# Second pair of value units: halves or whole units at the start of a hybrid attention block

## The chip, the cores and the metric

The kernel runs on one core of one Trainium2 chip. The metric is the time of one execution in device microseconds (us); the time of a kernel is the median of its runs. Engines are named as in the profile: PE is TensorE's matrix multiplication, PEld its loading of weights (the operand that stays in the array), DVE is VectorE, ACT is ScalarE, POOL is GpSimd, SP is SyncE, which here only starts transfers (DMAs). SPq and ACTq are the queues of SP and ACT from which DMAs are issued.

## The reference, cut to what matters

One layer over 256 tokens of width 2048, in float32. The input projection is the part that matters here: `h = rms_norm(x, norm_gain)`, `proj = einsum('btd,de->bte', h, w_in)`, and `w_in` has 9296 columns: queries, keys, values and gates of two groups of eight heads, then the indexer's queries (1024 columns), its one key (64) and its head weights (16).

```python
qa, ka, va, ga, qb, kb, vb, gb, qi, ki, wi = jnp.split(proj, offsets, axis=-1)
out_a = chunked_relpos_attention(heads(qa, H_A), heads(ka, H_A), heads(va, H_A), rel_bias[l])
out_b = dsa_sparse_attention(heads(qb, H_B), heads(kb, H_B), heads(vb, H_B), qi..., ki, wi, slopes)
y = jnp.concatenate([out_a * silu(ga), out_b * silu(gb)], axis=-1)
x = x + jnp.einsum('bte,ed->btd', y, w_out[l])
return rms_norm(x, final_gain)
```

The contraction runs over 2048 rows of `w_in`. The change touches only the first columns that are projected: half of the values of each group of heads (512 columns of `va` and 512 of `vb`), with the indexer's 80 narrow columns beside the latter.

## The kernel before, in words

**Precision.** Every float32 operand of a projection is written as the sum of two numbers of TensorE's fast float32 type: `hi`, the rounded value, and `lo`, what is left. ACT makes `hi` by a copy with rounding, DVE makes `lo` by a subtraction, and PE runs three products for each: hi by hi, hi by lo and lo by hi. Activations go through the same (`a_hi` by ACT in `a_part`, L723, and `a_lo` by DVE in `a_part`, L1040).

**Blocks and units.** The weights are read in blocks of 512 columns. A block is 16 slices of 128 rows, and two slices make a unit (512 KB), of which a block has eight. A unit passes through one of four slots of a ring (`RING = 4`, `raw_slots`, `hi_slots`, `lo_slots`): SP issues its load, ACT rounds it, DVE subtracts, PE multiplies. `lo_done` counts units that DVE has finished, and SP waits on it before it loads into the slot again; `mm_done` counts units that PE has finished, and ACT waits on it before it rounds into the slot again.

**The first sixteen units.** The first two blocks run together, so that PE has enough to do for each arriving slice of `x`. `STARTS` (L53) gives the order: plain unit (512 columns of `va`), broad unit (512 columns of `vb` and 80 narrow ones, 592 in all), in turn for u = 0 to 3, then the rest. Position p in this list has slot p % 4. A plain slice takes PE 6 matmuls of 512 columns (three products for two halves of the tokens, L481), a broad slice 12 of 320 and 272 columns (L489, L491).

**Halves.** The first `2 * HALVED` positions are not handled as whole units. With `HALVED = 2` these are p = 0 to 3: the first pair (p = 0 and 1, slices k = 0 and 1 of `x`) and the second pair (p = 2 and 3, slices k = 2 and 3). Each of the four units is loaded as two DMAs of 256 KB (L326, L329), rounded by two ACT instructions (L739, L744), subtracted by two DVE instructions (L1053, L1057), with waits of its own for each half, and PE takes them slice by slice (L495 to L510): plain slice k, broad slice k, plain slice k + 1, broad slice k + 1. Here PE starts the first product of a slice once its `hi` is there and waits for `lo` only before the last. ACT's order is a_part(k), hi of the plain half, hi of the broad half; DVE's is the same with lo.

**Whole units.** From p = 2 * HALVED on, the loops over `STARTS` of each engine take over. SP (L332): wait for `lo_done >= p - 3`, then for a plain unit its load (L336) and the next two slices of `x` (L338, from L318), for a broad one the narrow columns (L340, from L312) and the load (L341). ACT (L751): for a plain unit wait for the two slices of `x`, two a_part (L724), then hi of the unit (L695); for a broad one hi (L703). DVE (L1074): two a_part (L1045) and lo (L995), or lo (L1065). PE (L512 to L521): waits for the `a_lo` of both slices and for `lo_done >= p + 1`, so for the whole unit including its lo, and then runs all its products.

**After the start.** Twenty more blocks go through the same ring in loops: indexer queries, queries and keys of the second group, values, queries, keys and gates, then four blocks of `w_out`, with the attention's steps interleaved. They are the same in both kernels. The end is a short serial part: last residual sum, final norm, and the store of the output.

Of the kernel before, what the change touches and what calls it, by code (L numbers as in the profile page):

```python
# [47 lines left out]
UNITS = KT // UK  # L48
RING = 4
PAIRED = 4  # L50
HALVED = 2
PLAIN, BROAD = 0, 1
STARTS = ([(kind, u) for u in range(PAIRED) for kind in (PLAIN, BROAD)] +  # L53
          [(kind, u) for kind in (PLAIN, BROAD) for u in range(PAIRED, UNITS)])
# [4 lines left out]
def hybrid_block(nc, xT, x, norm_gain, w_blocks, w_narrow, rel_bias, wo_blocks, final_gain, out):  # L59
# [7 lines left out]
    with ExitStack() as ctx:  # L67
# [6 lines left out]
        def sem(name):  # L74
            return ctx.enter_context(nc.semaphore(name))
# [80 lines left out]
        lo_done = sem("lo_done")  # L156
        mm_done = sem("mm_done")
        xT0_landed = sem("xT0_landed")
        half_landed = [sem(f"half_landed{p}") for p in range(2 * HALVED)]
        xT_landed = [sem(f"xT_landed{c}") for c in range(UNITS)]  # L160
# [121 lines left out]
        def narrow_loads(p):  # L282

            return sum(kind == BROAD and q % RING == p % RING for q, (kind, _) in enumerate(STARTS[:p + 1]))
# [14 lines left out]
        @block.sync  # L299
        def _(sp):  # L300
            def load(u, src):
                sp.dma_start(w_raw[:, u % RING, :], src).then_inc(w_landed[u % RING], 16)


            def load_features(u, rows):
                half, j = u // 4, u % 4
                c = (j % 2) * CB + half * T
                sp.dma_start(w_raw[:, u % RING, :].rearrange("p (q c) -> p q c", q=4),
                             rows[:, 4 * (j // 2):4 * (j // 2) + 4, c:c + T]).then_inc(w_landed[u % RING], 16)

            def load_narrow(p, u):
                sp.dma_start(raw_wide[:, p % RING, :, CB:WIDE],  # L312
                             w_narrow[:, u * UK * NARROW:(u + 1) * UK * NARROW].rearrange("p (k c) -> p k c", k=UK)
                             ).then_inc(nw_landed[p % RING], 16)

            def load_xT(u):
                k = slice(UK * u, UK * u + UK)
                sp.dma_start(xT_land[:, k, :], xT[:, k, :]).then_inc(xT_landed[u], 16)  # L318

            for u in range(HALVED):  # L320
                for kk in range(UK):
                    c = slice(kk * CB, kk * CB + CB)
                    landed = half_landed if kk == 0 else w_landed
                    if u == 0 and kk == 1:
                        sp.dma_start(xT_land[:, 1, :], xT[:, 1, :]).then_inc(xT_landed[0], 16)
                    sp.dma_start(w_raw[:, 2 * u, c], w_blocks[VA_FIRST, u, :, c]).then_inc(landed[2 * u], 16)  # L326
                    if kk == 0:
                        load_narrow(2 * u + 1, u)
                    sp.dma_start(raw_wide[:, 2 * u + 1, kk, 0:CB],  # L329
                                 w_blocks[ROW_VB, u, :, c]).then_inc(landed[2 * u + 1], 16)  # L330
                load_xT(u + 1)
            for p, (kind, u) in enumerate(STARTS):  # L332
                if p >= 2 * HALVED:
                    sp.wait_ge(lo_done, p - RING + 1)
                    if kind == PLAIN:
                        load(p, w_blocks[VA_FIRST, u, :, :])  # L336
                        if u + 1 < UNITS:
                            load_xT(u + 1)  # L338
                    else:
                        load_narrow(p, u)  # L340
                        sp.dma_start(raw_wide[:, p % RING, :, 0:CB],  # L341
                                     w_blocks[ROW_VB, u, :, :].rearrange("p (k c) -> p k c", k=UK)
                                     ).then_inc(w_landed[p % RING], 16)

            def feature_block(g, row):
                for u in range(UNITS):
                    sp.wait_ge(lo_done, g * UNITS + (u - RING + 1))
                    load_features(u, w_blocks[ds(row, 1), :, :, :].rearrange("o u p c -> p (o u) c"))

            def token_block(g, row):  # L350
                for u in range(UNITS):
                    sp.wait_ge(lo_done, g * UNITS + (u - RING + 1))
                    load(u, w_blocks[ds(row, 1), u, :, :].rearrange("o p c -> (o p) c"))

            with sp.Fori(G_QI, G_VB) as g:
                feature_block(g, g - G_QI)
            with sp.Fori(G_VB, G_VA) as g:
                token_block(g, g - (G_VB - ROW_VB - 1))
            token_block(G_VA, ROW_VA)
            with sp.Fori(G_QKA, G_OUT) as g:  # L360
                feature_block(g, g)
            with sp.Fori(G_OUT, G_END) as g:
                for u in range(UNITS):
                    sp.wait_ge(lo_done, g * UNITS + (u - RING + 1))
                    load(u, wo_blocks[ds(g - G_OUT, 1), u, :, :].rearrange("o p c -> (o p) c"))

            for n, (m, c) in enumerate(VECTOR_PARTS):
                sp.wait_ge(vector_scaled, n + 1)
                sp.dma_start(out[m * P:m * P + P, c], z_gain[:, m, c]).then_inc(out_landed, 16)

            sp.wait_ge(out_landed, 16 * (len(VECTOR_PARTS) + 1))
# [54 lines left out]
        def _(pe):  # L426
# [67 lines left out]

            for u in range(HALVED):  # L495
                for kk in range(UK):
# [15 lines left out]
            for p, (kind, u) in enumerate(STARTS):  # L512
                if p >= 2 * HALVED:
                    a_pass = (plain_pass, broad_pass)[kind]
# [172 lines left out]
        def _(act):  # L687
# [9 lines left out]
            def split_hi_wide(p):  # L697

                s = p % RING
                act.wait_ge(w_landed[s], 16 * (p // RING + 1))  # L700
                act.wait_ge(nw_landed[s], 16 * narrow_loads(p))
                act.wait_ge(mm_done, p - RING + 1)
                nc.scalar.activation(hi_wide[:, s, :, 0:WIDE], raw_wide[:, s, :, :], ACT.Copy).then_inc(hi_done, 1)  # L703

            def block_out(g, dst):
# [21 lines left out]

            for u in range(HALVED):
                for kk in range(UK):
# [21 lines left out]
            for p, (kind, u) in enumerate(STARTS):  # L751
                if p >= 2 * HALVED:
                    if kind == PLAIN:
                        act.wait_ge(xT_landed[u], 16)
                        for k in range(UK * u, UK * u + UK):
                            a_part(k)
                        split_hi(0, p)
                    else:
                        split_hi_wide(p)
                    for v in SQUARES.get(p, ()):  # L760
                        square_x(v)
                if p == len(STARTS) - 2:
                    nc.scalar.preload_act_table(ACT.Sqrt)
# [775 lines left out]
```

## Time and profile before

| | |
|---|---|
| median of 3 runs | 528.06 us (527.35 to 528.13) |
| the profiled execution | 527.96 us |
| its span, first to last instruction | 525.8 us |
| around the span | 2.16 us |
| TensorE clock granted, mean over the span | 0.997 |
| PE busy | 517.1 us, 98% |
| PE's weight load, DVE, ACT busy | 453.3, 367.2, 273.6 us |

The page of the profile gives one execution. Busy times overlap, since engines run beside each other. The record of a matmul lasts from its start to the modelled end of its way through the array, so records of consecutive matmuls overlap, and the pace of PE is read from start to start. "Idle before" in a row is the time in which the engine had nothing to run, with the name of what released it.

### The profile page before, as it was taken

How to read it: one execution, taken by the hardware profiler on the slowest of the kernel's cores; microseconds unless marked ns; L12 is line 12 of the kernel's file. 1: busy time of each engine (PE TensorE's matmuls, PEld its weight loads, DVE VectorE, ACT ScalarE, POOL GpSimd, SP SyncE). 2: the span in 40 equal slices, each digit the busy share in tenths (PEclk: the TensorE clock that was granted, in tenths of full speed). 3: DMA queues.
4: the chain of work that ended last, by engine and by line, in shares of the span. 5: the costliest groups of instructions: out<-in, count | busy, mean ns of one | idle time of the engine just before them, and what ended most of it. 6: DMA issues, size and time to landing. Idle time of an engine off the chain costs nothing.

```text
span 525.8 us, 8278 instructions
## 1 busy us (share of the span) xinstructions
PE 517.1 (98%) x2912; PEld 453.3 (86%) x2912; DVE 367.2 (70%) x555; ACT 273.6 (52%) x403; POOL 30.4 (6%) x47
## 2 busy tenths in 40 slices
PE   8999999999999999999999999999999999999994
PEld 6989999888888888888888888888888888888883
DVE  5898777675756787868666767586877887646454
ACT  5876455444444434445464737365555566434342
POOL 1000054040500000000000000000000000000000
PEclk9999999999999999999999999999999999999998
DMA  7983788656675566563745554645545775566614
GB/s 274 351 262 126 241 268 277 210 170 199 211 243 186 172 201 199 178 196 113 239 155 166 158 182 146 195 153 169 163 157 186 253 237 178 186 199 181 216 43 160
DMA packets 75356, 102.53 MB, mean 195 GB/s; under 512 B 5536, under 2 KB 63808, under 8 KB 75072
## 3 DMA queue, kind: packets, MB, share of 16 engines
q1 hardware_dynamic: 73744, 96.61, 57.4%
q0 software_dynamic: 1296, 5.01, 2.9%
q10 hardware_dynamic: 288, 0.52, 0.3%
q8 instruction: 19, 0.31, 0.2%
q14 instruction: 9, 0.07, 0.1%
HBM read 99.24 MB, written 2.11 MB: 193 GB/s over the span
## 4 chain that ended last, share of the span: by engine, by line
PE 98%; DMA 1%; DVE 1%; issue 0%; DVEq 0%; ACT 0%; ACTq 0%; POOLq 0%
PE acc L461 39%; PE acc L465 19%; PE acc L432 8%; PE acc L431 8%; PE acc L430 8%; PE acc L481 4%; PE acc L489 3%; PE aux L491 2%; PE aux L606 1%; PE aux L627 1%; DMA gain<-norm_gain 1%; PE aux L632 0%; PE aux L603 0%; PE aux L604 0%; PE aux L602 0%; PE aux L634 0%
## 5 line engine op out<-in xcount | busy, mean ns | idle before, releaser
L461 PE MATMUL acc<-acts,hi_slots 128*128 128x512 f32 (+1 forms) x896 | 276.9, 390 | 0.0
L995 DVE TENSOR_TENSOR lo_slots<-raw_slots,hi_slots 128x1024 fp32r<-128x1024 f32 x166 | 205.6, 1244 | 99.7 <-ACT hi_slots L695 98.9
L695 ACT ACTIVATE hi_slots<-raw_slots 128x1024 fp32r<-128x1024 f32 x166 | 175.1, 1057 | 148.5 <-PE acc L465 85.2
L465 PEld LDWEIGHTS acc<-acts,lo_slots 128*128 128x128 f32 x896 | 167.4, 188 | 34.0
L465 PE MATMUL acc<-acts,lo_slots 128*128 128x256 f32 (+1 forms) x896 | 174.1, 276 | 0.0
L461 PEld LDWEIGHTS acc<-acts,hi_slots 128*128 128x128 f32 x896 | 136.4, 189 | 0.1
L430 PE MATMUL acc<-hi_slots,acts 128*128 128x512 f32 x192 | 74.7, 389 | 0.0
L431 PE MATMUL acc<-lo_slots,acts 128*128 128x512 f32 x192 | 74.7, 389 | 0.0
L432 PE MATMUL acc<-hi_slots,acts 128*128 128x512 f32 x192 | 74.7, 389 | 0.0
L431 PEld LDWEIGHTS acc<-lo_slots,acts 128*128 128x128 f32 x192 | 36.0, 188 | 7.5
L430 PEld LDWEIGHTS acc<-hi_slots,acts 128*128 128x128 f32 x192 | 36.0, 188 | 7.5
L432 PEld LDWEIGHTS acc<-hi_slots,acts 128*128 128x128 f32 x192 | 36.0, 188 | 7.4
L718 ACT ACTIVATE low<-acc 128x512 f32<-128x512 f32 (+1 forms) x28 | 16.0, 573 | 16.7 <-PE acc L465 16.7
L481 PE MATMUL acc<-hi_slots,acts 128*128 128x512 f32 x64 | 18.0, 395 | 0.5 <-DVE acts L1038 0.4
L489 PE MATMUL acc<-hi_slots,acts 128*128 128x320 f32 x64 | 18.3, 312 | 0.1
L491 PE MATMUL aux<-hi_slots,acts 128*128 128x272 f32 x64 | 17.6, 285 | 0.0
L1024 DVE TENSOR_TENSOR qk<-acc,low 128x512 f32<-128x512 f32 (+1 forms) x16 | 11.0, 687 | 9.1 <-ACT low L718 9.1
L855 ACT ACTIVATE p<-p,neg_top,q_rate 128x256 f32<-128x256 f32 (+1 forms) x16 | 8.6, 537 | 16.0 <-DVE neg_top L1316 16.0
L422 POOL DMA_DIRECT2D qk<-x x1 | 0.5, 533 | 274.5 <-PE aux L606 274.5
L481 PEld LDWEIGHTS acc<-hi_slots,acts 128*128 128x128 f32 x64 | 11.5, 188 | 3.8 <-DVE acts L1038 1.3
L858 ACT ACTIVATE p<-p,neg_max 128x256 f32<-128x256 f32 (+1 forms) x16 | 7.1, 445 | 11.8 <-DVE neg_max L1312 11.8
L489 PEld LDWEIGHTS acc<-hi_slots,acts 128*128 128x128 f32 x64 | 12.0, 188 | 0.7 <-issue 0.5
(188 smaller groups left out, 450.1 us busy)
## 6 DMA issues: line engine op xcount, KB each, us to landing
raw_slots<-w_blocks SPq DMA_DIRECT2D x140, 512.0 KB, 4.1
raw_slots<-wo_blocks SPq DMA_DIRECT2D x32, 512.0 KB, 4.3
raw_slots<-w_blocks SPq DMA_DIRECT2D x8, 256.0 KB, 5.8
qk<-x POOLq DMA_DIRECT2D x1, 2048.0 KB, 11.9
qk<-xT SPq DMA_DIRECT2D x7, 256.0 KB, 6.0
o<-ext_dram POOLq DMA_DIRECT2D x1, 1024.0 KB, 9.0
fgain<-final_gain POOLq DMA_DIRECT2D x1, 1024.0 KB, 8.0
out<-o SPq DMA_DIRECT2D x2, 512.0 KB, 3.0
```

What stands on the lines that cost most here:

```text
L430: nc.tensor.matmul(dst, a_hi[:, k, t], hi, start=start, stop=False)
L431: nc.tensor.matmul(dst, a_hi[:, k, t], lo, start=False, stop=False)
L432: return nc.tensor.matmul(dst, a_lo[:, k, t], hi, start=False, stop=stop)
L461: nc.tensor.matmul(whole, w_hi4[:, u % RING, q, f * HD:f * HD + HD], acts[:, k, :, tokens], start=(k == 0), stop=False)
L465: last = nc.tensor.matmul(acc[:, bank:bank + n], w_lo4[:, u % RING, q, f * HD:f * HD + HD], a_hi[:, k, tokens], start=False, stop=(k == KT ...
L481: last = nc.tensor.matmul(acc[:, m * CB:m * CB + CB], a[:, k, m * P:m * P + P], w[:, p % RING, c], start=start, stop=stop)
L489: nc.tensor.matmul(acc[:, (TM + m) * CB:(TM + m) * CB + PART], a[:, k, t], w[:, p % RING, c:c + PART], start=start, stop=stop)
L491: last = nc.tensor.matmul(aux[m][:, 0:REST], a[:, k, t], w[:, p % RING, c + PART:c + WIDE], start=start, stop=stop)
L695: nc.scalar.activation(hi_slots[:, s, 0:UK * CB], w_raw[:, s, :], ACT.Copy).then_inc(hi_done, 1)
L718: nc.scalar.activation(low[:, half, :, 0:n], parts[:, :, n:2 * n], ACT.Copy).then_inc(low_out, 1)
L995: nc.vector.tensor_tensor(lo_slots[:, s, 0:UK * CB], w_raw[:, s, :], hi_slots[:, s, 0:UK * CB].bitcast(f32), ALU.subtract).then_inc(lo_don ...
L1024: nc.vector.tensor_tensor(dst, parts[:, :, 0:T], low[:, half, :, :], ALU.add).then_inc(feat_out, 1)
```

## The change

The constant `HALVED` goes from 2 to 1. The first pair of units stays in halves. The second pair (p = 2 and 3) moves into the loops over `STARTS`, on every engine. Those loops had waits for a slot to come free that make no sense for the first round of the ring (they would ask for a count of 0 or less), so two of them are left out for p < 4.

```diff
-HALVED = 2
+HALVED = 1
...
             for p, (kind, u) in enumerate(STARTS):
                 if p >= 2 * HALVED:
-                    sp.wait_ge(lo_done, p - RING + 1)
+                    if p >= RING:
+                        sp.wait_ge(lo_done, p - RING + 1)
...
                 act.wait_ge(nw_landed[s], 16 * narrow_loads(p))
-                act.wait_ge(mm_done, p - RING + 1)
+                if p >= RING:
+                    act.wait_ge(mm_done, p - RING + 1)
```

What SP issues for the second pair, in order. Before: plain k = 2, narrow, broad k = 2, plain k = 3, broad k = 3, slices 4 and 5 of `x`. After: plain whole, slices 4 and 5 of `x`, narrow, broad whole. PE's order goes from plain 2, broad 2, plain 3, broad 3 to plain 2 and 3, broad 2 and 3.

## Rows read from the trace of the kernel before

**Rows 1.** The page: span and busy time, share and instructions of each engine.
```profile
span 525.8 us, 8278 instructions
PE 517.1 (98%) x2912; PEld 453.3 (86%) x2912; DVE 367.2 (70%) x555; ACT 273.6 (52%) x403; POOL 30.4 (6%) x47
```

**Rows 2.** All waits of PE over the whole span: us in total, times, longest.
```profile
PE acc L472 <- DVE ki_bd L1033: 1.1, 1, 1.1
PE acc L481 <- DVE acts L1038: 0.4, 1, 0.4
```

**Rows 3.** The page: the chain that ended last, by engine.
```profile
PE 98%; DMA 1%; DVE 1%; issue 0%; DVEq 0%; ACT 0%; ACTq 0%; POOLq 0%
```

**Rows 4.** Timeline of PE: start us, us (xcount), first matmuls of each slice or unit.
```profile
6.32 0.73 PE L481 MATMUL acc<-lo_slots,acts 128*128 128x512 f32 x2
...
12.17 1.09 PE L481 MATMUL acc<-hi_slots,acts 128*128 128x512 f32 x4
13.10 0.62 PE L481 MATMUL acc<-lo_slots,acts 128*128 128x512 f32 x2
13.55 0.31 PE L489 MATMUL acc<-hi_slots,acts 128*128 128x320 f32 x1
...
18.21 0.62 PE L481 MATMUL acc<-hi_slots,acts 128*128 128x512 f32 x2
...
24.21 0.62 PE L481 MATMUL acc<-hi_slots,acts 128*128 128x512 f32 x2
```

**Rows 5.** Timeline of ACT, 9.5 to 17 us: start us, us, [idle before].
```profile
9.57 0.51 ACT L724 ACTIVATE acts<-qk,gain 128x256 fp32r<-128x256 f32 x1
10.22 0.64 ACT L739 ACTIVATE hi_slots<-raw_slots 128x512 fp32r<-128x512 f32 x1
11.21 0.70 ACT L744 ACTIVATE hi_slots<-raw_slots 128x592 fp32r<-128x592 f32 x1 [0.36 <-DMA raw_slots<-w_blocks]
...
13.33 0.90 ACT L724 ACTIVATE acts<-qk,gain 128x256 fp32r<-128x256 f32 x2
14.48 1.07 ACT L695 ACTIVATE hi_slots<-raw_slots 128x1024 fp32r<-128x1024 f32 x1 [0.25 <-DMA raw_slots<-w_blocks]
16.66 1.20 ACT L703 ACTIVATE hi_slots<-raw_slots 128x1184 fp32r<-128x1184 f32 x1 [1.11 <-DMA raw_slots<-w_blocks]
```

**Rows 6.** Timeline of DVE, up to 19 us.
```profile
5.58 0.68 DVE L1053 TENSOR_TENSOR lo_slots<-raw_slots,hi_slots 128x512 fp32r<-128x512 f32 x1
...
10.89 0.69 DVE L1053 TENSOR_TENSOR lo_slots<-raw_slots,hi_slots 128x512 fp32r<-128x512 f32 x1
...
15.58 1.23 DVE L995 TENSOR_TENSOR lo_slots<-raw_slots,hi_slots 128x1024 fp32r<-128x1024 f32 x1 [0.38 <-ACT hi_slots L695]
17.88 1.39 DVE L1065 TENSOR_TENSOR lo_slots<-raw_slots,hi_slots 128x1184 fp32r<-128x1184 f32 x1 [1.08 <-ACT hi_slots L703]
```

**Rows 7.** Timeline of SP's queue, second pair and p = 4.
```profile
4.07 0.43 SPq L326 DMA_DIRECT2D raw_slots<-w_blocks  x1
...
7.02 0.45 SPq L318 DMA_DIRECT2D qk<-xT  x1
9.70 0.33 SPq L302 DMA_DIRECT2D raw_slots<-w_blocks  x1
```

**Rows 8.** Stretches: length, busy of PE, PEld, DVE, ACT, POOL, clock, DMA share, GB/s.
```profile
9.60:13.10 3.50, 3.50 (x22) 3.12 (x20) 3.08 (x7) 3.00 (x7) 0.00 (x0) 1.00 1.05 413
519.00:520.00 1.00, 0.00 (x0) 0.00 (x0) 0.93 (x5) 0.60 (x2) 0.00 (x0) 1.00 0.67 258
521.00:522.00 1.00, 0.00 (x0) 0.00 (x0) 1.00 (x3) 0.64 (x1) 0.00 (x0) 1.00 0.05 17
522.00:526.00 4.00, 0.00 (x0) 0.00 (x0) 0.12 (x1) 0.00 (x0) 0.00 (x0) 0.62 0.69 258
```

**Rows 9.** DMA issues of windows at 4.0 and 7.0 us: size, us from issue to landing.
```profile
raw_slots<-w_blocks SPq DMA_DIRECT2D x1, 256.0 KB, 6.1
...
qk<-xT SPq DMA_DIRECT2D x1, 256.0 KB, 6.1
```

## The prediction

> **What bounds the kernel now.** I read the page first: PE is busy for 517.1 of 525.8 us, and the chain that ended last lies on PE for 98% [rows 1, 3]. A busy PE need not be a PE without gaps, so the list of PE's waits comes next, and it is short: 1.1 us before the warm-up matmuls and 0.4 us before the first real one [rows 2]. After 5.2 us no wait of PE is recorded at all. Two small holes that the list leaves out lie in the first pair; they are ahead of the stretch that changes. What the reader is to see: from about 9 us to the last matmul PE is an unbroken stream, so whatever delays that stream once delays the end by the same amount, and whatever relieves ACT, DVE, SP or the DMA queue is worth nothing by itself.
>
> So the question is when PE can start the second pair. Now it starts slice k = 2 at 12.17 us, because it is done with the first pair then: hi of that half was made at 10.22 to 10.86 us [rows 5] and its lo at 10.89 to 11.58 us [rows 6], 0.6 us early. That 0.6 us is all the cover there is for a coarser step.
>
> **The change part by part.** *PE's own work* stays the same: two plain slices and two broad ones, in another order. From start to start the pair takes 18.21 - 12.17 = 6.04 us in halves, and the next pair, in whole units, 24.21 - 18.21 = 6.00 us [rows 4]. So 0.04 us are gained by fewer switches between banks.
>
> *The plain unit's landing.* Before, the half of k = 2 is issued at 4.07 us and lands 6.1 us later [rows 7, 9], and ACT takes it at 10.22 us. The queue is what it waits for: between 9.6 and 13.1 us the DMA engines are busy throughout and move 413 GB/s [rows 8]. The whole unit starts at the same place in the queue but must have another 256 KB through. Two ways to size that: 262 KB (262,144 bytes) at 413 GB/s are 0.63 us; or from the trace, the next half (broad k = 2) was taken by ACT at 11.21 us, as soon as it landed, with the 80 KB of narrow columns ahead of it, which at 413 GB/s are 0.20 us, so 11.21 - 0.20 = 11.01 us, 0.79 us after 10.22. I take 0.65 us, near the rate, because rows of longer runs of bytes should not be slower and the second figure may hold gaps between small transfers. So ACT could start hi at 10.87 us; between 10.7 and 11.0 us is what these two and a little more allow.
>
> *ACT.* It must now make a_part(2) and a_part(3) first. They start at 9.57 us as before, and a pair of them takes 0.90 us [rows 5], so ACT is free at about 10.4 us: the landing at 10.87 us comes last. Hi of the whole takes 1.07 us [rows 5], so 11.94 us.
>
> *DVE.* a_part(2) and a_part(3) end before that. Lo follows at 11.97 us (0.03 us after, as 14.48 + 1.07 is followed by 15.58 [rows 5, 6]) and takes 1.23 us [rows 6]: 13.20 us. DVE's halves (0.69 us each) would be 1.38 us, so whole is 0.15 us shorter in work; but PE needs both slices' lo before its first product, since the loop over whole units waits for the unit, where the halves let it start on one slice.
>
> *PE.* It starts about 0.05 us after lo (the first lo ended at 5.58 + 0.68 = 6.26 us and was used at 6.32 us [rows 4, 6]): 13.25 us against 12.17 us, which is 1.08 us late. After a stall the first matmul isn't prepared behind another; in rows 4 two matmuls after a stall at 6.32 us take 0.73 us, and 0.62 us in the stream at 13.10 us, so 0.11 us more. Sum: 1.08 + 0.11 - 0.04 = 1.15 us, of which I take **1.1 us**, since a landing a little sooner is as likely as one a little later.
>
> *The broad unit.* Its load now stands behind 256 KB of x (slices 4 and 5), which before came last and landed at 7.02 + 6.1 = 13.1 us [rows 7, 9]. The bytes up to there are the same, so now the broad unit lands at about 13.1 us. Hi takes 1.20 us and lo 1.39 us [rows 5, 6], with 0.05 us for handovers: 15.74 us. PE needs it when it is through with the plain unit, 13.25 + 0.11 + 2.76 = 16.12 us (2.76 us being two plain slices at 13.55 - 12.17 = 1.38 us each [rows 4]). So there is cover of 0.4 us, and its cost is nothing; without the cover each us of lateness would be a us at the end.
>
> *SP's queue and the ring.* SP issues five DMAs for the second pair instead of seven, all before 7 us, and then waits for lo_done >= 1 as before, at 9.70 us [rows 7]. The load of p = 4 is not moved and lands for 14.48 us [rows 5]. ACT is then still at hi of p = 3 (13.15 to 14.35 us) and two a_part (0.90 us), so hi of p = 4 runs from about 15.2 to 16.3 us instead of from 14.48 us, and DVE's lo to about 17.8 us; PE wants it at 18.21 + 1.1 = 19.3 us. The load of p = 6 waits for lo of p = 2, 13.20 us, some 0.5 us sooner than now; that of p = 7 for lo of p = 3, 15.74 us, 1.3 us later than now. PE wants p = 7 after the plain unit that now starts at 24.21 us [rows 4], at about 24.2 + 2.8 + 1.1 = 28.1 us; from SP's issue at 15.8 us to there are 12 us, so the delay is covered. The waits left out (slots free in the first round) cost and hid nothing.
>
> *What it is worth at the end.* PE's stream is without a gap from there on, so the 1.1 us stay to the end. Nothing downstream gives it back, since no wait of PE is recorded that would shrink.
>
> The profiled execution is 527.96 us, 0.10 us under the median of 528.06 us; the sum is 527.96 + 1.1 = 529.06 us, or 529.2 us against the median.
>
> **A rule of the skill against the row.** The rate that I take is the 413 GB/s of this stretch [rows 8]. The Trainium skill, "DMA: Bandwidth & Descriptors", section Specifications, limits one core's reads from HBM to about 358 GB/s. By that figure, as an estimate, the further 262,144 bytes would take 0.73 us and not 0.65, and the sum would be 1.2 us. The trace is above the limit in this stretch, so the measurement decides.
>
> **Rivals.** *Not slower: the plain unit lands early enough.* The place is ACT's start on hi of p = 2. If the unit, as one transfer, were there as soon as ACT is free (10.4 us), PE would start at 10.4 + 1.07 + 0.03 + 1.23 + 0.05 = 12.78 us, and the delay would be 0.61 + 0.11 - 0.04 = 0.7 us, so 528.8 us. This is a floor: ACT's and DVE's own work after a_part doesn't get shorter. A measurement of this kernel can tell about 0.2%, 1.06 us, from no change; the point from which this decides is ACT's start at about 10.8 us, 0.1 us before my forecast. For it: longer runs of bytes (4 KB instead of 2 KB a row) may be served faster. Against: the queue is full in either form [rows 8]. Nothing in this mechanism makes the kernel faster.
>
> *Two stalls: the broad unit lands late too.* If hi of p = 3 starts later than about 13.5 us, PE waits again. The cover is 0.4 us. By the worse sizing above (0.79 us for each 256 KB), x's 256 KB, the narrow columns and the broad unit take 3 x 0.79 + 0.20 = 2.57 us from a landing at 11.0 us, so 13.6 us, and PE would wait 0.1 us again; one more 256 KB at that price, if the queue served another transfer first, makes it 0.9 us. Together with the first stall about 2 us: 530.1 us.
>
> *The clock falls in the gap.* PE would stand still for 1 us. If the granted clock went from 2.4 to 1.2 GHz for the plain unit, its 2.76 us would be doubled: 529.2 + 2.8 = 532.0 us. Against it: PE has no work at all from 519 us on, yet the clock is still full from 521 to 522 us, and falls only in the stretch behind it [rows 8].
>
> *The change doesn't reach PE.* PE would have to be allowed to start on half of the unit as before. The loop's wait for lo_done >= p + 1 excludes it, and what is left would be the 0.04 us: 528.0 us. Or the stream has hidden slack later that takes the delay back; rows 2 speak against it.
>
> **How the numbers follow.** One stall of 0.9 to 1.4 us, my forecast: 0.62. The floor's neighbourhood, 0.6 to 0.9 us: 0.20. Two stalls: 0.12. The clock: 0.01. No effect or a gain: 0.05. Around each lies the scatter of the medians (527.35 to 528.13 us in three runs), some 0.4 us to either side, which at a forecast so near the bound of 1.06 us decides the sign much of the time. Of the forecast's 0.62 I give 0.41 to slower by over 0.2% and 0.21 to within; of the floor's 0.20, 0.02 to slower, 0.17 to within and 0.01 to faster; two stalls and the clock, 0.13, are slower; of the last 0.05, 0.02 within and 0.03 faster. That makes slower 0.56, within 0.40, faster 0.04. The range goes from the floor less the scatter, 528.4 us, to two stalls with it, 530.5 us.
>
> **What would show it.** In the profile after: one new wait of PE, at L481 for DVE's lo_slots of L995, of about 1 us at 12.3 us; hi of the first whole unit (L695) starting at 10.8 to 10.9 us with an idle time before it put down to the DMA; its lo ending at 13.2 us; the first broad whole hi (L703) at about 13.1 us and no second wait of PE; the first matmul of p = 4 at 19.3 us instead of 18.21; the last residual (L1489) 1.1 us later; clock 0.997 as before. A hi of p = 2 before 10.6 us, a second wait of PE, or a last matmul that isn't later by what the wait at 12 us is would make it wrong.

## The result, and the profile after

The changed kernel takes 529.09 us (median of 13 runs, 528.38 to 529.72) beside 527.72 us for the kernel before (13 runs, 527.35 to 528.13): a ratio of 1.0024 with a 95% interval of 1.0016 to 1.0032, so 1.3 us (0.8 to 1.7 us) slower by the ratio; the medians lie 1.4 us apart. The forecast was 529.2 us.

The page's busy line has hardly moved from [rows 1]. ACT and DVE have two instructions fewer each:

```profile
span 527.0 us, 8270 instructions
PE 516.7 (98%) x2912; PEld 453.4 (86%) x2912; DVE 367.6 (70%) x553; ACT 273.3 (52%) x401; POOL 31.0 (6%) x47
```

All waits of PE over the span, against [rows 2]. Line numbers have moved by up to two; L482 is L481 of before, L997 is DVE's lo of a whole plain unit:

```profile
PE acc L482 <- DVE acts L1040: 1.2, 1, 1.2
PE acc L473 <- DVE ki_bd L1035: 1.1, 1, 1.1
PE acc L482 <- DVE lo_slots L997: 1.0, 1, 1.0
```

The third row is new. The first, PE's wait before its first real matmul, was 0.4 us before and is 1.2 us in this execution; it must not be added, because the first pair is paced by its landings. ACT takes the second plain half of that pair at 8.29 us here and at 8.31 us before, and PE is at the same place afterwards.

Timeline of ACT, to be held against [rows 5] (L726 is a_part, L696 and L705 are hi of a plain and a broad unit):

```profile
8.29 0.64 ACT L741 ACTIVATE hi_slots<-raw_slots 128x512 fp32r<-128x512 f32 x1 [1.03 <-DMA raw_slots<-w_blocks]
8.94 0.70 ACT L746 ACTIVATE hi_slots<-raw_slots 128x592 fp32r<-128x592 f32 x1
9.58 0.91 ACT L726 ACTIVATE acts<-qk,gain 128x256 fp32r<-128x256 f32 x2
10.86 1.06 ACT L696 ACTIVATE hi_slots<-raw_slots 128x1024 fp32r<-128x1024 f32 x1 [0.37 <-DMA raw_slots<-w_blocks]
13.12 1.19 ACT L705 ACTIVATE hi_slots<-raw_slots 128x1184 fp32r<-128x1184 f32 x1 [1.20 <-DMA raw_slots<-w_blocks]
14.22 0.89 ACT L726 ACTIVATE acts<-qk,gain 128x256 fp32r<-128x256 f32 x2
15.02 1.05 ACT L696 ACTIVATE hi_slots<-raw_slots 128x1024 fp32r<-128x1024 f32 x1
```

Timeline of DVE, against [rows 6]:

```profile
11.95 1.23 DVE L997 TENSOR_TENSOR lo_slots<-raw_slots,hi_slots 128x1024 fp32r<-128x1024 f32 x1 [0.71 <-ACT hi_slots L696]
14.35 1.39 DVE L1067 TENSOR_TENSOR lo_slots<-raw_slots,hi_slots 128x1184 fp32r<-128x1184 f32 x1 [1.17 <-ACT hi_slots L705]
```

Timeline of PE, against [rows 4]; in order: start of p = 2, start of p = 3, start of p = 4, last matmul of the kernel:

```profile
13.32 0.70 PE L482 MATMUL acc<-hi_slots,acts 128*128 128x512 f32 x2 [1.00 <-DVE lo_slots L997]
...
16.17 0.30 PE L490 MATMUL acc<-hi_slots,acts 128*128 128x320 f32 x1
...
19.41 0.62 PE L482 MATMUL acc<-hi_slots,acts 128*128 128x512 f32 x2
...
519.58 0.39 PE L433 MATMUL acc<-hi_slots,acts 128*128 128x512 f32 x1
```

The reader is to see one chain and one sum. The whole unit lands for 10.86 us; hi runs to 11.92, lo to 13.18, PE starts at 13.32 us instead of 12.17. Position 4 starts at 19.41 us and not at 18.21: 1.20 us later. The last matmul before was this one:

```profile
518.38 0.39 PE L432 MATMUL acc<-hi_slots,acts 128*128 128x512 f32 x1
```

It is 1.20 us later after, and the span is 1.2 us longer (527.0 against 525.8). Nothing of the delay was given back in 500 us, and nothing was added. The experiments below bear this out: in all fourteen profiled executions of this case the last matmul starts 500.15 to 500.18 us after the first matmul of p = 4, whatever happened ahead of it. So the place of p = 4 on the time axis tells the whole effect of an edit on a profiled execution. The clock's mean is 0.996 and was 0.997.

The chain that ended last shows the same from behind. Between 4 and 13.3 us it runs over things that it did not touch before there, where it lay on PE:

```profile
4.08 6.75 DMA raw_slots<-w_blocks
10.83 0.02 issue
10.86 1.07 ACT hi_slots L696
11.93 0.02 issue
11.95 1.24 DVE lo_slots L997
13.19 0.14 issue
13.32 3.01 PE acc L482 x12
```

### The profile page after: what moved, and what is told of

The parts are those of the page before. It is cut to its first block, busy times and chain, and to the rows that moved or that the text cites. A ratio compares the mean times of both kernels' runs of the same rounds, so it can differ in the third digit from the quotient of the medians.

```text
span 527.0 us, 8270 instructions
## 1 busy us (share of the span) xinstructions
PE 516.7 (98%) x2912; PEld 453.4 (86%) x2912; DVE 367.6 (70%) x553; ACT 273.3 (52%) x401; POOL 31.0 (6%) x47
## 4 chain that ended last, share of the span: by engine, by line
PE 96%; DMA 1%; DVE 1%; SPq 1%; ACT 0%; issue 0%; DVEq 0%; ACTq 0%
PE acc L462 38%; PE acc L466 19%; PE acc L432 8%; PE acc L431 8%; PE acc L433 8%; PE acc L482 4%; PE acc L490 2%; PE aux L492 2%; DMA raw_slots<-w_blocks 1%; PE aux L607 1%; PE aux L628 1%; PE aux L633 0%; PE aux L604 0%; PE aux L635 0%; PE aux L605 0%; PE aux L603 0%
## 5 line engine op out<-in xcount | busy, mean ns | idle before, releaser
L997 DVE TENSOR_TENSOR lo_slots<-raw_slots,hi_slots 128x1024 fp32r<-128x1024 f32 x167 | 206.7, 1243 | 99.9 <-ACT hi_slots L696 98.9
L696 ACT ACTIVATE hi_slots<-raw_slots 128x1024 fp32r<-128x1024 f32 x167 | 176.2, 1058 | 148.5 <-PE acc L466 84.3
L433 PEld LDWEIGHTS acc<-hi_slots,acts 128*128 128x128 f32 x192 | 36.0, 188 | 7.5
L431 PEld LDWEIGHTS acc<-hi_slots,acts 128*128 128x128 f32 x192 | 36.0, 188 | 7.5
L482 PE MATMUL acc<-hi_slots,acts 128*128 128x512 f32 x64 | 18.1, 394 | 2.2 <-DVE acts L1040 1.2
L490 PE MATMUL acc<-hi_slots,acts 128*128 128x320 f32 x64 | 18.3, 311 | 0.0
L482 PEld LDWEIGHTS acc<-hi_slots,acts 128*128 128x128 f32 x64 | 11.5, 188 | 5.4 <-DVE acts L1040 1.9
L1067 DVE TENSOR_TENSOR lo_slots<-raw_slots,hi_slots 128x1184 fp32r<-128x1184 f32 x7 | 9.7, 1392 | 4.4 <-ACT hi_slots L705 4.4
## 6 DMA issues: line engine op xcount, KB each, us to landing
qk<-x POOLq DMA_DIRECT2D x1, 2048.0 KB, 10.8
```

The costliest lines, as they stand in the source:

```text
L431: nc.tensor.matmul(dst, a_hi[:, k, t], hi, start=start, stop=False)
L433: return nc.tensor.matmul(dst, a_lo[:, k, t], hi, start=False, stop=stop)
L482: last = nc.tensor.matmul(acc[:, m * CB:m * CB + CB], a[:, k, m * P:m * P + P], w[:, p % RING, c], start=start, stop=stop)
L490: nc.tensor.matmul(acc[:, (TM + m) * CB:(TM + m) * CB + PART], a[:, k, t], w[:, p % RING, c:c + PART], start=start, stop=stop)
L696: nc.scalar.activation(hi_slots[:, s, 0:UK * CB], w_raw[:, s, :], ACT.Copy).then_inc(hi_done, 1)
L997: nc.vector.tensor_tensor(lo_slots[:, s, 0:UK * CB], w_raw[:, s, :], hi_slots[:, s, 0:UK * CB].bitcast(f32), ALU.subtract).then_inc(lo_don ...
```

## The experiments

Three theories. **A**: the cost is that PE must wait for lo of the whole first unit, whose landing, hi and lo now lie one behind the other on the path; the broad unit behind it is just covered. **B**: the cost lies in the coarser or reordered loads themselves. **C**: it lies elsewhere (ring, clock). All variants ran beside the kernel before on the same chip; ratios are against it.

**Take away the wait, keep everything whole.** PE's loop over whole units, for p < RING (hi_first_both) or for p = 2 alone (hi_first_plain):

```diff
-                    pe.wait_ge(lo_done, p + 1)
-                    for k in range(UK * u, UK * u + UK):
-                        a_pass(p, k, a_hi, hi_slots)
-                        a_pass(p, k, a_hi, lo_slots)
-                        last = a_pass(p, k, a_lo, hi_slots, stop=(k == KT - 1))
+                    ks = range(UK * u, UK * u + UK)
+                    pe.wait_ge(hi_done, p + 1)
+                    for k in ks:
+                        a_pass(p, k, a_hi, hi_slots)
+                        a_pass(p, k, a_lo, hi_slots)
+                    pe.wait_ge(lo_done, p + 1)
+                    for k in ks:
+                        last = a_pass(p, k, a_hi, lo_slots)
```

> Units p = 2 and 3 stay whole in load, hi and lo, but PE runs the products that need only hi (8 of 12 matmuls of the plain unit, 16 of 24 of the broad one) before it waits for lo. Theory A (the cost is PE's wait for lo of the first whole unit, nothing else): hi of p = 2 is done at 11.9 us, before PE is through with the first pair at 12.2 us; lo at 13.2 us, before it is wanted at 12.2 + 8 x 0.23 = 14.0 us. Broad: wanted at 15.0 us, hi at 14.3 us, lo at 15.7 us and wanted at 15.0 + 2.1 = 17.1 us. So no wait of PE after the first pair, first matmul of p = 4 at 18.2 us, and the time of the kernel before, 1.00 of it (0 +- 0.3 us), 1.2 to 1.3 us under the changed kernel. Theory B (it is the coarser load and its order that cost): loads are those of the changed kernel, so 1.2 to 1.3 us over before.

Measured: 527.72 us against 527.85, ratio 0.9999 (0.9988 to 1.0010). PE's waits are down to the warm-up's:

```profile
PE acc L473 <- DVE ki_bd L1045: 1.1, 1, 1.1
```

and its stream, from the timeline, has no gap: the hi products of p = 2, its lo products, and p = 4 at 18.07 us.

```profile
12.06 2.01 PE L482 MATMUL acc<-hi_slots,acts 128*128 128x512 f32 x8
13.91 1.08 PE L482 MATMUL acc<-lo_slots,acts 128*128 128x512 f32 x4
...
18.07 0.62 PE L482 MATMUL acc<-hi_slots,acts 128*128 128x512 f32 x2
```

The loads, hi and lo are those of the changed kernel, and the whole loss is gone. B and C fall with this one run for the 1.2 us: the loads, the ring and the clock don't cost it by themselves. The landing stays a link of A's chain, as x_ahead will show.

> Only p = 2 has the products with hi first; p = 3 waits for its lo before all, as in the changed kernel. Theory A with its second cover: the stall at 12.2 us goes, so PE wants the broad unit at 12.2 + 2.8 = 15.0 us, but its lo is done at 15.7 us. The stall moves there: 15.8 - 15.0 = 0.8 us, with 0.1 us of start, so 0.8 to 0.9 us over before. If the cover of the broad unit was real and not only lent by the first stall: 0. Theory B: 1.2 to 1.3 us over before.

Measured: 529.20 us, ratio 1.0024 (1.0014 to 1.0033), which is 0.7 to 1.7 us over before. The stall moved as foretold, to the broad unit (L490, DVE's L1077). These are all waits of PE in the profiled execution:

```profile
PE acc L473 <- DVE ki_bd L1045: 1.1, 1, 1.1
PE acc L482 <- ACT hi_slots L751: 1.0, 1, 1.0
PE acc L490 <- DVE lo_slots L1077: 0.8, 1, 0.8
PE acc L482 <- DVE acts L1050: 0.3, 1, 0.3
```

From p = 2 at 12.78 us to p = 4 at 19.79 us PE takes 7.01 us, 1.0 us more than the 6.00 us of an unbroken pair [rows 4]; expected were 0.8 to 0.9. The second row, the wait for hi of the first pair's second half (L751), is no effect of the edit: all landings came late in this execution, that half for 8.91 us instead of 8.3 us. So the 0.4 us of cover that the prediction gave the broad unit was lent by the first stall.

```profile
12.78 2.02 PE L482 MATMUL acc<-hi_slots,acts 128*128 128x512 f32 x8
14.63 1.08 PE L482 MATMUL acc<-lo_slots,acts 128*128 128x512 f32 x4
...
19.79 0.63 PE L482 MATMUL acc<-hi_slots,acts 128*128 128x512 f32 x2
```

**The same, with x out of the broad unit's way** (slices 4 and 5 issued behind the broad load):

```diff
                         load(p, w_blocks[VA_FIRST, u, :, :])
-                        if u + 1 < UNITS:
+                        if p > 2 and u + 1 < UNITS:
                             load_xT(u + 1)
...
                                      ).then_inc(w_landed[p % RING], 16)
+                        if p == 3:
+                            load_xT(u + 1)
```

> Only p = 2 with the products that need hi first, as in hi_first_plain, and slices 4 and 5 of x issued behind the broad unit. If what stopped PE in hi_first_plain was the broad unit's landing behind x (cover used up once the first stall is gone): it lands 0.6 us sooner, lo at 15.1 us and not 15.7 us, wanted at 15.0 us, so 0.2 us over before in place of 1.0 us. If not: the time of hi_first_plain.

Measured: 528.06 us against 527.95, ratio 1.0001 (0.9992 to 1.0010). ACT takes the broad unit 1.53 us after the plain one, where it was 2.20 us in hi_first_plain (11.50 to 13.70 us):

```profile
11.32 1.06 ACT L708 ACTIVATE hi_slots<-raw_slots 128x1024 fp32r<-128x1024 f32 x1 [0.42 <-DMA raw_slots<-w_blocks]
12.85 1.20 ACT L717 ACTIVATE hi_slots<-raw_slots 128x1184 fp32r<-128x1184 f32 x1 [0.47 <-DMA raw_slots<-w_blocks]
```

Most of that second stall was therefore the broad unit's landing behind 256 KB of x. A rest of it is left that the list of waits leaves out. From p = 2 to p = 4 PE takes 6.38 us, 0.38 us more than the 6.00 us of an unbroken pair, where the expectation had 0.2 us: lo of the broad unit ends at 15.46 us and PE starts on it at 15.61 us. The times don't resolve so little; their interval goes from 0.4 us under before to 0.5 us over it.

```profile
12.55 2.07 PE L484 MATMUL acc<-hi_slots,acts 128*128 128x512 f32 x8
...
18.93 0.63 PE L484 MATMUL acc<-hi_slots,acts 128*128 128x512 f32 x2
```

> hi_first_both with slices 4 and 5 of x behind the broad unit: no wait of PE after the first pair in either, so 0 +- 0.3 us against before. It can't beat before by more than the 0.04 us of fewer switches, since before has no wait there either; a gain beyond 0.3 us would mean that late landings cost before something in its median run.

Measured: 527.87 us, ratio 1.0001 (0.9992 to 1.0010). Both edits together don't beat before; in the profiled execution PE goes from p = 2 to p = 4 in 6.00 us, without a gap.

**More on the landing.** x_ahead issues the same 256 KB ahead of the plain unit:

```diff
                     if kind == PLAIN:
+                        if p == 2:
+                            load_xT(u + 1)
                         load(p, w_blocks[VA_FIRST, u, :, :])
-                        if u + 1 < UNITS:
+                        if p > 2 and u + 1 < UNITS:
```

> The changed kernel with the 256 KB of slices 4 and 5 of x issued ahead of the plain unit of the second pair, not behind it. Theory A with the landing on the path: the unit lands 0.63 to 0.68 us later, so hi starts at 11.5 us, PE at 14.0 us; 1.9 us over before, 0.65 us over the changed kernel, us for us. The broad unit lands as before at 13.1 us and stays covered. If ACT and DVE and not the landing set the start: no change against the changed kernel.

Measured: 529.72 us, 1.87 us over before by the medians, ratio 1.0037 (1.0024 to 1.0050), which is 1.3 to 2.6 us; there are only five runs. In the profiled execution the first pair lands 0.4 us earlier than in the changed kernel's, so the step is read from one landing to the next. Both ends are places where ACT waited for a DMA: from hi of the first pair's second plain half (7.85 us) to hi of the whole unit (11.13 us) it is 3.28 us, and in the changed kernel 2.57 us (8.29 to 10.86 us): 0.71 us more, a little above the 0.63 to 0.68 us expected. From p = 2 (13.60 us) to p = 4 (19.68 us) PE takes 6.08 us, as in the changed kernel, so the broad unit stayed covered.

```profile
7.85 0.64 ACT L743 ACTIVATE hi_slots<-raw_slots 128x512 fp32r<-128x512 f32 x1 [0.21 <-DMA raw_slots<-w_blocks]
...
9.12 0.91 ACT L728 ACTIVATE acts<-qk,gain 128x256 fp32r<-128x256 f32 x2
11.13 1.06 ACT L698 ACTIVATE hi_slots<-raw_slots 128x1024 fp32r<-128x1024 f32 x1 [1.11 <-DMA raw_slots<-w_blocks]
```

half_loads loads as before and handles whole; in SP's first loop, and in ACT's:

```diff
-            for u in range(HALVED):
+            for u in range(HALVED + 1):
...
+                        if p < RING:
+                            act.wait_ge(half_landed[p], 16)
```

> Loads of the second pair in halves, in the order of the kernel before; hi, lo and products whole as in the changed kernel. Theory A: the second half of the plain unit lands behind the narrow columns and half of the broad unit, at 11.8 us and not 10.8, so hi from 11.9 us, lo to 14.2 us, PE from 14.4 us: 2.2 us over before, 1.0 us over the changed kernel. Theory B (the coarser load costs): loads are those of before, so the time is that of before.

Measured: 530.62 us, 2.8 us over before by the medians, ratio 1.0053 (1.0039 to 1.0067). Read in the same way, ACT's hi of the unit comes 3.55 us after that of the first pair's second plain half (8.58 to 12.13 us), 0.98 us more than in the changed kernel, as expected; the medians give some more (1.5 us against the changed kernel, by six runs).

whole_loads is its mirror image, the kernel before with the second pair's loads whole (x behind them), hi, lo and products in halves:

```diff
-            for u in range(HALVED):
+            for u in range(1):
...
-                    landed = (half_landed, w_landed)[kk]
+                    landed = (half_landed, w_landed)[kk] if u == 0 else w_landed
```

> The kernel before (hi, lo and products in halves) with the second pair loaded as whole units: plain, narrow, broad, and slices 4 and 5 of x behind them. Theory A (PE's demand for the whole unit's lo costs, not the form of the load): plain lands at 10.8 us, its first half's hi is done at 11.5 us and lo at 12.2 us, wanted at 12.2 and 13.1 us; the broad unit lands at 12.5 us, its first hi done at 13.2 us, wanted at 13.5 us. No wait of PE: time of before, 0 +- 0.3 us. Theory B (coarser loads cost 1.2 us): 1.2 us over before.

Measured: 528.04 us against 527.95, ratio 1.0005 (0.9996 to 1.0014), and no wait of PE after the first pair. PE goes from p = 2 to p = 4 in 6.04 us, exactly as before:

```profile
12.07 1.09 PE L484 MATMUL acc<-hi_slots,acts 128*128 128x512 f32 x4
...
18.11 0.62 PE L484 MATMUL acc<-hi_slots,acts 128*128 128x512 f32 x2
```

Whole loads cost nothing that can be told here, and B's 1.2 us lie outside the interval. A unit that is handled whole wants to be loaded whole: halves interleaved with another unit only bring its last byte later.

**Halve only lo.**

```diff
+                        if p == 2:
+                            dve.wait_ge(hi_done, p + 1)
+                            for kk, done in ((0, half_lo), (1, lo_done)):
+                                nc.vector.tensor_tensor(w_lo[:, p, kk, :], ...)
...
-                    pe.wait_ge(lo_done, p + 1)
+                    pe.wait_ge(*((half_lo, 3) if p == 2 else (lo_done, p + 1)))
```

> The changed kernel, in which only DVE's lo of the unit p = 2 comes as two instructions of 512 columns and PE waits for the first before slice 2 and for the second before slice 3. Theory A: PE starts one half lo after hi, 11.93 + 0.03 + 0.69 + 0.15 = 12.8 us and not 13.3 us, so 0.5 us of the 1.2 to 1.3 us are given back; it then wants the broad unit at 15.6 us and its lo is done at 15.7 us, which takes 0.1 to 0.2 us back. 0.8 to 0.9 us over before. If hi and the landing alone cost: no change.

Measured: 529.01 us, ratio 1.0023 (1.0014 to 1.0033): the forecast gain of 0.3 to 0.5 us against the changed kernel isn't resolved by the times. The profiled execution (530.63 us) had its slices of x 2 us late, but distances within it can be read. From ACT's hi of the unit (12.63 us) to PE's start (14.56 us) it is 1.93 us, against 13.32 - 10.86 = 2.46 us in the changed kernel: 0.53 us sooner, as expected. From there to p = 4 it is 6.42 us, not 6.09, so the broad unit takes 0.33 us back: its lo ended at 17.51 us, and PE started on it at 17.66 us.

```profile
14.56 0.70 PE L482 MATMUL acc<-hi_slots,acts 128*128 128x512 f32 x2
...
20.98 0.63 PE L482 MATMUL acc<-hi_slots,acts 128*128 128x512 f32 x2
```

**Is the order of x part of the cost?** The changed kernel with x behind the broad unit, twice, each beside the changed kernel itself:

> The changed kernel with slices 4 and 5 of x issued behind the broad unit, as in the kernel before, not ahead of it. Theory A: the broad unit lands 0.6 us sooner, but it was covered, so no change against the changed kernel: 1.2 to 1.4 us over before. If the moved 256 KB were part of the cost: up to 0.6 us less than that.

> The changed kernel unaltered, on the chip of the three others and beside the same runs of before: 1.2 to 1.4 us over before. Its scatter is to be compared as well: if the landing sets PE's start in it, its runs scatter as the landings do, while before PE's own stream cuts off the early side.

Measured: x_behind 528.73 us, ratio 1.0014 (1.0005 to 1.0023); after_again 529.02 us, 1.0028 (1.0017 to 1.0038). The two differ by 0.3 us, so the pair was run a second time:

> The same kernel as x_behind, beside a third set of runs of the changed kernel: its 0.8 us over before stood against 1.1 us. Theory A says that the order of x costs nothing while the broad unit is covered: both 1.2 us over before within 0.2 us. If x directly behind the plain unit delays that unit's landing, or if the cover fails in part of the runs: 0.3 us less than the changed kernel again.

> The changed kernel unaltered, for comparison with x_behind_again on the same chip: 1.1 to 1.4 us over before.

Measured: x_behind_again 528.92 us, 1.0019 (1.0008 to 1.0029); after_third 529.04 us, 1.0020 (1.0009 to 1.0032). Over both, x_behind has a median of 528.90 us (22 runs) and the changed kernel, with its first runs, 529.08 us (31 runs). The profiles show neither of the two ways in which the order of x could cost. There is no second stall: from p = 2 to p = 4 it is 6.04 and 6.08 us in the two of x_behind, and 6.09, 6.04 and 6.04 us in the three of the changed kernel. And the plain unit doesn't land sooner: from the first pair's second plain half to it ACT takes 2.60 us in x_behind_again, and 2.57 and 2.63 us in the changed kernel's first and third trace (3.00 us in after_again). The intervals of the four ratios overlap. A share of 0 to 0.3 us for the order of x stays open.

The expectation on scatter didn't come out clearly: the middle half of the changed kernel's runs spans 0.6 us (31 runs), that of the runs of before beside them and the others 0.5 us (93 runs).

## Why the prediction was right, and one term of it not

- *PE is an unbroken stream, so a delay stays.* Shown: 1.20 us at p = 4, 1.20 us at the last matmul.
- *The landing.* ACT's start on hi was put at 10.87 us and is 10.86 us. That it fits to 0.01 us is luck: in the changed kernel's other two traces it is 10.80 and 10.61 us. The sizing holds without the luck: from issue to landing it is 6.75 us for the whole unit against 6.1 us for the half, so 0.65 us for another 256 KB, the smaller of the two sizings; the larger would have been 0.14 us late. That the landing and not ACT's own work set the start is shown by x_ahead, which passed it on us for us.
- *The rate.* The changed kernel moves 405 GB/s from 9.6 to 13.1 us, near the 413 GB/s that the forecast took. The limit of about 358 GB/s that the Trainium skill gives ("DMA: Bandwidth & Descriptors", Specifications) would, as an estimate, have put the landing 0.08 us later than the 0.65 us taken; the trace stands above that limit in both kernels.
- *hi, lo.* Lo was to end at 13.20 us and ends at 13.18 us.
- *Handover to PE.* The term that was mis-sized: 0.05 us was taken from a short stall, 0.14 us was measured (13.18 to 13.32 us). The first pair of matmuls took 0.70 us, 0.08 us and not 0.11 us more than in the stream. Start to p = 4 took 6.09 us against 6.04 us, so the saving by fewer switches is hidden in the restart. The sum of 1.15 us became 1.20 us; rounding it down to 1.1 us went the wrong way.
- *The total.* That 529.2 us stands so close to 529.09 us is in part luck. The delay was put at 1.1 us, and the runs give 1.3 us by the ratio; the median of before, on which it was added, was 528.06 us in three runs and is 527.72 us in thirteen. The two errors pull against each other.
- *The broad unit covered.* hi at 13.12 us (13.1 foretold), lo to 15.74 us (15.74), PE at p = 3 at 16.17 us with no wait. Right as the kernel stands; hi_first_plain shows that the cover exists only behind the first stall.
- *The ring.* p = 4's hi started at 15.02 us, foretold 15.2, with no effect on PE. The count of transfers in the prediction is wrong: for the second pair SP issues four instead of six, not five instead of seven. Nothing in the sum rests on it.
- *Rivals.* The floor of 0.7 us would have needed a landing before 10.8 us, which did not come in this execution. In after_third it did, a little: ACT starts hi at 10.61 us, PE at 13.08 us, and p = 4 at 19.12 us, still 0.91 us later than before. There was one stall, not two. The clock did not fall: 1.00 was granted from 12.2 to 13.3 us and from 13.3 to 16.2 us, its higher level, and two matmuls behind the restart take 0.63 us, as in the stream before. "Not reaching PE" is out by the new wait.

The bound of 0.2% was 1.06 us. The measured 1.3 us lies above it, and its interval (0.16 to 0.32%) still includes it; so a chance of 0.56 against 0.40 was about as much as the sum could say.

## What to carry to other kernels

Before a step is made coarser, compare the moment when the consumer would be free with the moment when the whole piece is through every stage: the stages' times for the whole piece lie one behind the other, and only the gap that the finer version had (0.6 us here) is cover. When PE is gapless to the end, a stall of 1 us at the start costs 1 us at the end. A coarse piece need not cost anything if the consumer first takes the part that needs fewer stages (here the products with hi); it is the demand for the last stage before any work that costs. The size of the load costs only through that demand: whole_loads didn't pay for it, and x_ahead paid for every later byte. And a cover found behind a stall is no cover once the stall is mended: look for the next late piece before counting the gain.

## What had not been expected of the hardware

The landings at the start move from execution to execution. All kernels here load the first pair alike, yet ACT took its second plain half, where it had waited for the landing, at 7.50 to 8.91 us (8.31 us before, 8.91 us in hi_first_plain, 7.50 us in hi_both_x_behind). The whole plain unit was taken at 10.39 to 11.50 us in the kernels that load it whole and directly behind that pair, and at 12.63 us in the one execution of lo_halves in which slices of x came 2 us late. Much of this movement is shared: from the first of these to the second it is 2.57 to 2.64 us in six traces. But it is 3.00 us in after_again and 3.44 us in hi_both_x_behind. Distances between landings within one trace are therefore the better measure, and still not a safe one from a single trace. A single profile's wait before the first matmul (0.4 and 1.2 us here) says nothing of the change.

PE's pace at the start isn't always the same either. In half_loads and in lo_halves the first four matmuls on real data take 2.08 us, and 1.25 us in both main kernels, although the granted clock reads 1.00 from 5.0 to 8.0 us in all of them. In half_loads PE was through the first pair some 1.6 us later than in the changed kernel, so its stall is shorter in the list (0.7 us) though p = 4 starts later (20.64 against 19.41 us). Why PE is slower there isn't shown.
